# Openings, endings and tail of the expert stage reordered, and the experts' third matrix loaded with neighbouring rows in one partition

## The edit

- In the third matrix, a partition held rows 128 apart; now it holds neighbouring rows. A load of two rows takes, from each partition, two rows that lie behind one another in HBM (8 KB) in place of two rows of 4 KB apart. To match, `turn` transposes every fourth column of the gated product in place of 128 neighbouring ones.
- Opening of the first pair: TensorE does not wait for the slot factors and for all copies of the embedding product before the first `up`, but before the first `down`. ScalarE makes three of these copies later, and VectorE makes the tables for surplus slots later, behind the first pieces of the pair.
- Opening of the pair in the loop: the slot product comes before the gather, the gather uses other banks, the scatter of the pair before stands ahead of the first `up`, and ScalarE and VectorE take one more piece first.
- Ending of a pair with none gathered behind it: the last turn stands between the two halves of the last but one `down`, and the order of the last pieces is changed.
- Tail: the gate pieces are split one by one between parts of the norm, and the gate product, the sigmoids and the adds go by halves of the columns, both token tiles first.

The diff, with unchanged lines and the middle of the moved tables left out:

```diff
@@ -424,7 +424,7 @@
...
-        G_FIRST = (0, 2, 1, 3)
+        G_FIRST, G_OWN = (0, 2, 1, 3), (0, 1, 4, 5)
@@ -511,12 +511,12 @@
...
                 j = s % FJ
-                w = a[("w1_moe", "w3_moe", "w2_moe")[m]].rearrange("o e (k p) n -> p (o e) k n", p=P)
-                w = w[:, bass.ds(e, 1)]
                 if m < 2:
+                    w = a[("w1_moe", "w3_moe")[m]].rearrange("o e (k p) n -> p (o e) k n", p=P)[:, bass.ds(e, 1)]
                     w = w[:, :, 4 * part:4 * part + 4, j * 512:(j + 1) * 512]
                 else:
-                    w = w[:, :, 4 * j + 2 * part:4 * j + 2 * part + 2, :]
+                    w = a["w2_moe"].rearrange("o e (j p k) n -> p (o e) j k n", p=P, k=4)[:, bass.ds(e, 1)]
+                    w = w[:, :, j, 2 * part:2 * part + 2, :]
                 return w.rearrange("p o k n -> p (o k) n")
@@ -599,8 +599,9 @@
...
+                rows = src.rearrange("p (n c) -> p c n", c=4)
                 for c in range(4):
-                    last = pe.transpose(ps[:, bank, c * P:(c + 1) * P], src[:, c * P:(c + 1) * P], ident)
+                    last = pe.transpose(ps[:, bank, c * P:(c + 1) * P], rows[:, c, :], ident)
                 last.then_inc(done, 1)
@@ -1050,7 +1051,7 @@
...
-            def gather(banks, slot_bank):
+            def gather(banks):
@@ -1061,9 +1062,25 @@
...
                     last.then_inc(m_xg_ps, 1)
+            def gather_own(b):
+                for q in range(4):
+                    if q == 2:
+                        pe.wait_ge(m_ysb, b * 4 + 0)
+                    for c in range(2):
+                        for t in range(NT):
+                            chunk, to = slice((2 * q + c) * P, (2 * q + c + 1) * P), slice(c * SEQ, (c + 1) * SEQ)
+                            pe.matmul(ps[:, G_OWN[q], to], hn_hi[:, t, chunk], sel[:, t, :], start=(t == 0), stop=False)
+                            last = pe.matmul(ps[:, G_OWN[q], to], hn_lo[:, t, chunk], sel[:, t, :],
+                                             start=False, stop=(t == NT - 1))
+                    last.then_inc(m_xg_ps, 1)
+            def slots(bank):
                 for u in range(2):
                     for t in range(NT):
-                        last = pe.matmul(ps[:, slot_bank, 2 * u:2 * u + 2], sel[:, t, u * P:(u + 1) * P].bitcast(F32),
+                        last = pe.matmul(ps[:, bank, 2 * u:2 * u + 2], sel[:, t, u * P:(u + 1) * P].bitcast(F32),
                                          gsel[:, u, t, :], start=(t == 0), stop=(t == NT - 1))
@@ -1082,9 +1099,9 @@
...
             pe.wait_ge(pp_sb, 1)
-            gather(G_FIRST, 4)
-            pe.wait_ge(m_slot, 1)
-            pe.wait_ge(pp_sb, 2 * NT)
+            gather(G_FIRST)
+            slots(4)
             def pair(b, opening, own, following):
@@ -1108,8 +1125,8 @@
...
-                def down(s):
-                    for part in range(2):
+                def down(s, parts=(0, 1)):
+                    for part in parts:
                         i = MOE_AT[2, s, part]
@@ -1128,9 +1145,12 @@
...
                     pe.wait_ge(m_sT, b * 2 + 0)
-                    gather(G_BANK, 3)
+                    slots(3)
+                    gather_own(b)
+                    pe.wait_ge(m_slot, b + 1)
+                    scatter(b * 4 - 2)
                 up(0, 0)
-                if not opening:
+                if not opening and not own:
                     pe.wait_ge(m_slot, b + 1)
@@ -1138,20 +1158,32 @@
...
                 for s in range(STEPS):
-                    if s + 1 < STEPS:
+                    final = s == STEPS - 1
+                    if not final:
                         up(0, s + 1)
-                    pe.wait_ge(gated_sb, b * STEPS + (HALF_FJ + s + 1))
-                    turn(2 * (s % 2), gated[:, s % 2, :], m_gTps)
-                    if s + 1 < STEPS:
+                    if not final or following:
+                        pe.wait_ge(gated_sb, b * STEPS + (HALF_FJ + s + 1))
+                        turn(2 * (s % 2), gated[:, s % 2, :], m_gTps)
+                    if not final:
                         up(1, s + 1)
...
                         pe.wait_ge(m_sT, b * 2 + 2)
-                        gather(G_BANK, 3)
+                        gather(G_BANK)
+                        slots(3)
                     pe.wait_ge(gated_lo, b * STEPS + (HALF_FJ + s + 1))
...
                         scatter(b * 4)
-                    down(s)
+                    if opening and s == 0:
+                        pe.wait_ge(m_slot, 1)
+                        pe.wait_ge(pp_sb, 2 * NT)
+                    if s == STEPS - 2 and not following:
+                        down(s, (0,))
+                        pe.wait_ge(gated_sb, b * STEPS + (HALF_FJ + STEPS))
+                        turn(2 * ((s + 1) % 2), gated[:, (s + 1) % 2, :], m_gTps)
+                        down(s, (1,))
+                    else:
+                        down(s)
                     if s == FJ:
@@ -1169,20 +1201,19 @@
...
                 turn_h(5, half)
-            for t in range(NT):
-                for j in range(2):
-                    for half in range(2):
-                        i = 2 * j + half
-                        if t == 0:
-                            pe.wait_ge(lo_rdy, npair * PER_PAIR + (P_MOE + i + 1))
-                        wh, wl = split_of(i, 512) if i < SPLIT else (
-                            w.rearrange("p (k n) -> p k n", n=512) for w in (last_hi, last_lo))
-                        for k in range(4):
-                            if t == 0 and j == 0:
-                                pe.wait_ge(n_lo, KC * 5 + 4 * half + k + 1)
-                            xk = tuple(v[:, 4 * half + k, t * P:(t + 1) * P] for v in (xs_hi, xs_lo))
-                            last = product(ps[:, GATE_BANK[t][j], :], xk, (wh[:, k, :], wl[:, k, :]),
-                                           half == 0 and k == 0, half == 1 and k == 3)
+            for j, half, t in ((0, 0, 0), (0, 0, 1), (0, 1, 0), (0, 1, 1), (1, 0, 0), (1, 1, 0), (1, 0, 1), (1, 1, 1)):
+                i = 2 * j + half
+                if t == 0:
+                    pe.wait_ge(lo_rdy, npair * PER_PAIR + (P_MOE + i + 1))
+                wh, wl = split_of(i, 512) if i < SPLIT else (
+                    w.rearrange("p (k n) -> p k n", n=512) for w in (last_hi, last_lo))
+                for k in range(4):
+                    if t == 0 and j == 0:
+                        pe.wait_ge(n_lo, KC * 5 + 4 * half + k + 1)
+                    xk = tuple(v[:, 4 * half + k, t * P:(t + 1) * P] for v in (xs_hi, xs_lo))
+                    last = product(ps[:, GATE_BANK[t][j], :], xk, (wh[:, k, :], wl[:, k, :]),
+                                   half == 0 and k == 0, half == 1 and k == 3)
+                if half == 1:
                     last.then_inc(gt_ps, 1)
@@ -1539,6 +1570,7 @@
...
             proj_out(0, 0)
+            splits(P_MOE + 2)
@@ -1550,14 +1582,10 @@
...
             tokens_hi(0, G_FIRST)
-            act.wait_ge(piece_used, P_PROJ_O + 1)
-            for j, t in ((0, 1), (1, 0), (1, 1)):
-                proj_out(j, t)
-            splits(P_MOE + 2)
...
             def pair(b, opening, own, following):
-                at = [SPLIT]
+                at = [1 if own else SPLIT]
@@ -1591,7 +1619,7 @@
...
                 if own:
-                    tokens_hi(b * 4)
+                    pieces(1)
                 act.wait_ge(m_slot_ps, b + 1)
@@ -1599,6 +1627,11 @@
...
                 act.wait_ge(m_slot, b + 1)
+                if own:
+                    tokens_hi(b * 4, G_OWN)
+                if opening:
+                    for j, t in ((0, 1), (1, 0), (1, 1)):
+                        proj_out(j, t)
                 silu_of(0)
@@ -1612,14 +1645,17 @@
...
                     else:
-                        pieces(MOE_AT[2, s - 1, 1] + 2)
+                        pieces(MOE_AT[2, s, 1 if following else 0])
                     act.wait_ge(m_gTps, b * STEPS + (s + 1))
...
                     tokens_hi(b * 4 + 4)
-                pieces(PER_PAIR + 1)
-                y_first(1)
-                pieces(PER_PAIR + 2)
+                    pieces(PER_PAIR + 1)
+                    y_first(1)
+                    pieces(PER_PAIR + 2)
+                else:
+                    pieces(PER_PAIR)
+                    y_first(1)
@@ -1630,32 +1666,41 @@
...
-            for half in range(2):
-                norm_hi(5, range(4 * half, 4 * half + 4))
+            def gate_piece(i):
+                act.wait_ge(raw_in[i % RAW], npair * (16 * PER_PAIR // RAW) + 16 * ((P_MOE + i) // RAW + 1))
+                if i < SPLIT:
+                    act.wait_ge(piece_used, npair * PER_PAIR + (P_MOE + i - SPLIT + 1))
+                act.activation(w_hi[:, i, :] if i < SPLIT else last_hi, raw[:, i % RAW, :], ACT.Copy).then_inc(hi_rdy, 1)
+            gate_piece(1)
+            norm_hi(5, range(0, 4))
+            norm_hi(5, range(4, 8))
```

(141 more changed lines are left out.)

## What the kernel has to compute

```python
def swiglu(xn, w1, w3, w2):
    return (jax.nn.silu(xn @ w1) * (xn @ w3)) @ w2

    # the odd layer: 8 experts, D_MODEL 1024, EXPERT_D_FF 3584, all float32
    def run_block(args):
        tok, gate, e = args
        xb = x_pad[tok]
        hb = jax.nn.silu(xb @ w1[e]) * (xb @ w3[e])
        return (hb @ w2[e]) * gate[:, None]
    ...
    # behind it, in each layer
        gate = jax.nn.sigmoid(rmsnorm(h, ln_ple[i]) @ w_ple_gate[i])
        h = h + gate * (p[i] @ w_ple_proj[i])
    return rmsnorm(h, ln_final)
```

## Where the time went without the edit

| | before |
|---|---|
| median of 3 runs | 1733.73 us (1732.4 to 1736.25) |
| the profiled execution: its own time, its span | 1735.31 us, 1733.1 us |
| busy, share of the span: TensorE matmul, weight load | 96%, 81% |
| busy: VectorE, ScalarE | 77%, 62% |
| mean granted TensorE clock | 0.977 of full speed |
| HBM read | 447.92 MB, 259 GB/s over the span |
| loads of the experts' weights | 336 of 1024 KB, median 7.1 us to landing |

### Its profile

How to read it: one execution, slowest core, us unless ns; L and a number is a source line. 1 busy time by engine, 2 the same in 40 slices (tenths; PEclk the granted TensorE clock), 3 DMA queues, 4 the chain that set the end, 5 groups by cost and what they waited for, 6 DMA issues and landing times.

```text
span 1733.1 us, 21069 instructions
## 1 busy us (share of the span) xinstructions
PE 1658.9 (96%) x8532; PEld 1407.2 (81%) x8532; DVE 1338.1 (77%) x1210; ACT 1071.3 (62%) x955; POOL 42.0 (2%) x32
## 2 busy tenths in 40 slices
PE   7989999998998998899999999999999999999996
PEld 6977888877997996788888888888888887888875
DVE  5766666664875565888988988989889887889885
ACT  5545434355553235677777777777777776777766
POOL 0000000000000620000000000000000000000000
PEclk9999999998999998999999999999999999999999
DMA  9534555554530012699999999998999997999980
GB/s 302 188 113 170 186 194 176 189 171 121 170 122 25 26 50 90 229 377 358 359 370 345 352 368 373 360 375 317 368 370 366 360 378 260 368 373 361 366 326 25
DMA packets 220188, 450.34 MB, mean 260 GB/s; under 512 B 10270, under 2 KB 58300, under 8 KB 220092
## 3 DMA queue, kind: packets, MB, share of 16 engines
q1 hardware_dynamic: 219404, 447.95, 72.5%
q10 hardware_dynamic: 688, 1.05, 0.2%
HBM read 447.92 MB, written 1.05 MB: 259 GB/s over the span
## 4 chain that ended last, share of the span: by engine, by line
PE 63%; DVE 2%; ACT 2%; issue 1%; DVEq 0%; ACTq 0%
PE ps L559 19%; PE ps L560 18%; PE ps L561 18%; PE ps L603 1%; PE ps L933 1%; PE ps L945 1%; PE ps L949 1%; ACT w_hi L1204 1%; DVE w_lo L1691 0%; PE ps L1078 0%; PE ps L1077 0%; PE ps L1059 0%; PE ps L1061 0%; DVE odd L2015 0%; ACT L1216 0%
## 5 line engine op out<-in xcount | busy, mean ns | idle before, releaser
L1691 DVE TENSOR_TENSOR w_lo<-raw,w_hi 128x2048 fp32r<-128x2048 f32 x423 | 964.9, 2296 | 221.2 <-ACT w_hi L1204 220.9
L1204 ACT ACTIVATE w_hi<-raw 128x2048 fp32r<-128x2048 f32 x423 | 810.4, 1917 | 256.2 <-PE ps L561 252.8
L559 PE MATMUL ps<-w_hi,x_both 128*128 128x512 f32 x1096 | 440.6, 402 | 18.4 <-DVE x_both L1715 8.5
L561 PE MATMUL ps<-w_hi,x_both 128*128 128x512 f32 x1096 | 433.2, 395 | 0.0
L560 PE MATMUL ps<-w_lo,x_both 128*128 128x512 f32 x1096 | 432.6, 395 | 0.0
L559 PEld LDWEIGHTS ps<-w_hi,x_both 128*128 128x128 f32 x1096 | 209.7, 191 | 63.6 <-issue 5.7
L561 PEld LDWEIGHTS ps<-w_hi,x_both 128*128 128x128 f32 x1096 | 209.1, 191 | 45.5
L560 PEld LDWEIGHTS ps<-w_lo,x_both 128*128 128x128 f32 x1096 | 209.7, 191 | 42.0
L559 PE MATMUL ps<-w_hi,ff 128*128 128x512 f32 x576 | 227.6, 395 | 3.6 <-DVE ff L2240 3.6
L560 PE MATMUL ps<-w_lo,ff 128*128 128x512 f32 x576 | 227.7, 395 | 0.0
L561 PE MATMUL ps<-w_hi,ff 128*128 128x512 f32 x576 | 225.7, 392 | 0.0
(11 more groups left out here) (344 smaller groups left out, 1393.4 us busy)
## 6 DMA issues: line engine op xcount, KB each, us to landing
raw<-in_w_moe SPq DMA_DIRECT2D x336, 1024.0 KB, 7.1
raw<-in_w_dense SPq DMA_DIRECT2D x42, 1024.0 KB, 5.0
raw<-in_w_in_odd SPq DMA_DIRECT2D x16, 1024.0 KB, 5.7
raw<-in_w_in_even SPq DMA_DIRECT2D x12, 1024.0 KB, 10.8
raw<-in_w_ple_gate SPq DMA_DIRECT2D x8, 1024.0 KB, 6.4
raw<-in_w_out_even SPq DMA_DIRECT2D x4, 1024.0 KB, 5.8
raw<-in_w_out_odd SPq DMA_DIRECT2D x4, 1024.0 KB, 5.4
raw<-in_w_ple_proj SPq DMA_DIRECT2D x2, 1024.0 KB, 4.9
```

The costliest lines, as they stand in the source:

```text
L559: pe.matmul(acc, lh, rh, start=first, stop=False)
L561: return pe.matmul(acc, ll, rh, start=False, stop=final)
L1204: act.activation(w_hi[:, n % SPLIT, :], raw[:, n % RAW, :], ACT.Copy).then_inc(hi_rdy, 1)
L1691: dve.tensor_tensor(w_lo[:, n % SPLIT, :], raw[:, n % RAW, :], w_hi[:, n % SPLIT, :].bitcast(F32), ALU.subtract).then_inc(lo_rdy, 1)
```

## Measured

Change in run time: -0.79%.

| | before | after |
|---|---|---|
| median, lowest to highest | 1733.73 us (1729.76 to 1736.25, 5 runs) | 1719.78 us (1718.94 to 1721.04, 5 runs) |
| ratio, 95% interval | | 0.9921 [0.9907, 0.9935] |
| profiled execution: its own time, its span | 1735.31 us, 1733.1 us | 1719.78 us, 1717.6 us |

The kernel is 14 us (0.8%) faster. The two profiled executions lie 15.5 us apart, since that of before was among its slower ones. The page after: engine, busy us, share of the span.

The account below looks back on a forecast made before the run. The prediction took TensorE to bound the expert stage, with the time to gain at the seams: 9.6 us of waits + 4 clock - 1 tables - 1 turns = about 12 us less, 1722 us, between 1714 and 1738 us.

Parts of the forecast that it names:

- In the steady steps nothing can be gained: Expert stage: TensorE is busy 239.97 of 240 us and waits for no load, so 8 KB runs gain zero.
- Four waits, 9.6 us, go: TensorE's waits for slot factors, low part of last gated block, gathered tokens and last gate piece: nearly all 9.6 us go.
- the sum: Whole kernel: 9.6 + 4 - 1 - 1 = about 12 us less, giving 1722 us.
- 1 us for the tables that VectorE makes while it feeds the first pieces: First pair's opening: tables now run while VectorE feeds first pieces; with ring and slack, a cost of 1 us.
- About 4 us come back from the clock: Behind the seams' waits: half clock loses about 6 us in all; shorter gaps give back about 4 us.
- The other seams: Seams besides the first pair's opening: half clock behind their waits loses an estimated 3 us together.
- 1 us for the turns that read every fourth column: The 56 turns, four transposes in 0.44 us each: strided reads cost 1 us as the likeliest.
- their doubling as the way to a slower kernel: Turns: strided reads double each 0.44 us, adding 25 us on TensorE, 1746 us; chance of slower 0.18.

Follow-up runs that it names:

- The reordering alone: The changed kernel with the third matrix loaded as before and the turn back on neighbouring columns: 1718.42 us, ratio 0.9914.

## Review

### Why the prediction was right

The prediction was 1722 us and faster; the kernel took 1719.78 us, against 1733.73 us before. The main cause of the gain is that TensorE waits 10.8 us less where pairs of experts open and end, and in the tail (13.9 us of waits before, 3.1 us after, in the profiled executions, which lie 15.5 us apart). About 6.5 us more are the clock of TensorE, an estimate from its stretches at half clock. The reordering alone makes all of it: it gives 1718.42 us (0.9914 of before), and the new layout of the third matrix alone gives 1732.36 us beside 1732.11 us (1.0002, interval 0.9992 to 1.0011).

- *In the steady steps nothing can be gained, since TensorE is busy for 239.97 of 240 us.* It held. After the change it is busy for 239.99 us. The HBM runs of 8 KB in place of 4 KB took 14,336 packets away (220188 to 205852) and moved no wait.
- *Four waits, 9.6 us, go.* All went. With the last turn alone put back, TensorE waits twice 1.8 us again and the time is 4.7 us more. With the gate product, the sigmoids and the adds put back in their old order, the waits for gate pieces are 2.6 us and the time is 3.1 us more.
- *Left out of the sum: the end of the last pair.* TensorE waited 2.0 us for the low part of the last y block and 2.3 us for the summed h, both listed in the view that the prediction used. VectorE had a low part of a gate piece (2.29 us) ahead of each. The change puts them behind, and 0.2 and 0.3 us remain; with this order alone put back, the two waits are 2.2 and 1.5 us, the clock is 0.50 for 6.8 us behind them and the time is 3.7 us more. This is the largest error of the sum, 3.8 us too small a gain.
- *1 us for the tables that VectorE makes while it feeds the first pieces.* Too small. The block of 3.6 us held up the gated product and the low part behind it, so TensorE waited 2.2 us in the first pair. With the tables cut into four parts these waits are gone and the time is 2.7 us less, 1717.11 us. In the profiled execution of the change a stretch of 3.4 us at half clock behind the waits cost 1.7 us more; with the tables cut, such a stretch stood at the first gather in its place, so these 1.7 us can't be put down to the tables.
- *About 4 us come back from the clock.* Right in kind, and the part of the sum that was mis-sized. The opening of the first pair lost about 3 us, as predicted. The other seams were taken at 3 us together, but in the profiled execution they lost about 5 us, and about 6.5 us came back in all. The size can't be read from one trace. In the profiled execution of before, the granted clock was 0.50 for 6.8 us at the first opening and for 3.3 to 3.4 us in four later places; with the layout alone, which has the same waits, it was full in three of these later places, the three that cost time. The kernel before spreads over 6.5 us in five runs (1729.76 to 1736.25) and the changed one over 2.1 us. That the clock makes this spread is what the traces suggest; no run shows it by itself. The mean clock of the single executions speaks for it only in part: of 13 runs of the kernel before, the two slowest (1735.3 us) had 0.976 and 0.977, but another with 0.977 took 1732.28 us.
- *1 us for the turns that read every fourth column; their doubling as the way to a slower kernel.* The weight load went from 141 to 207 ns, but the four transposes of a turn only from 0.44 to 0.47 us. For 56 turns this makes 1.7 us, and from the first gather to the end the change took 1023.2 us and the reordering alone 1021.4 us. So the 1 us was a little too small. The Trainium skill, "SBUF — State Buffer", section "Door 1: The DMA port swizzle", says that SBUF is read in lines of 16 bytes and that each access that crosses to a new line pays a penalty. By that, every column of the turn lies in a new line, and the trace agrees in kind: the load is 66 ns longer for 128 columns. The same note names a stride of 4 float32 as how far one goes for free; read so, the 66 ns speak against it. Of four loads' 264 ns more, the turn shows 30 ns, so most of it is hidden.
- *Left out: what follows the last matmul.* The sum takes TensorE as the engine that sets the end. In the changed kernel ScalarE and VectorE do so from 1684.8 us on, with table loads of 1.28 us on ScalarE, and 9.0 us are left behind the last matmul in place of 7.7 us.

The errors partly cancel. The gain was too small by 3.8 us at the end of the last pair and, in the profiled execution, by about 2.5 us from the clock; the cost was too small by 1.2 us at the opening (2.2 us of waits, not 1 us) and by 0.7 us in the turns. The mechanism held, but that the sum of 12 us came so near the measured 14 us was luck in part.

### What to carry to other kernels

Where the main engine is full in the steady state, list every one of its waits at the seams, then look at what the engine it waits for did just before: work that nobody needs yet, standing ahead of what the full engine needs next, can be moved for the whole length of the wait. Where the moved work lands matters as much. Here a block of small operations of 3.6 us made new waits of 2.2 us, and cutting it into parts over several steps removed them. When the waits of the full engine in a tail are gone, look at the chain again: here it had moved to ScalarE and VectorE, and what less work there would give was not tried.

### What the runs showed of the hardware

- The same wait of 1.8 us at the end of the last pair was followed by half clock (1.2 GHz, for 3.4 us) in the profiled execution of the kernel before, 1.4 us after its end, and not with the layout alone changed. Likewise with the tables cut into four parts the clock fell at 693.9 us behind a wait of 1.0 us, and with the tables in one block, behind the same wait, it did not. The Trainium skill, "TensorE: Matmul & The Clock Gate", section "What's actually happening", says that the gate's watch of activity runs freely and does not start with the kernel; the traces agree, since the places of the half clock shift between executions with like waits. So a single profile does not tell what a wait costs: 1.8 us without the half clock, about 3.5 us with it (an estimate, from 3.4 us at half clock).
- A stretch at half clock need not cost anything: in the kernel before, that of 3.4 us at 1699.7 us lay beside ScalarE's part of the norm, which was on the chain that ended last there, and TensorE was not.
- A stationary operand read with a stride of four float32 took 207 ns to load in place of 141 ns, and a transpose behind another in the turn took about 0.118 us in place of 0.110 us (0.47 and 0.44 us by four).
- Larger packets from HBM (8 KB in place of 4 KB for a third of the expert weights) left the landing time at 7.2 us beside 7.1 us, and the rate at 358 GB/s beside 359 GB/s.
